# Cache compression moved into the steps of the prompt attention, and maxima for both kv heads in one operation

**Trace summary.** How to read it: one execution, slowest core, us unless ns; L and a number is a source line. 1 busy time by engine, 2 the same in 40 slices (tenths; PEclk the granted TensorE clock), 3 DMA queues, 4 the chain that set the end, 5 groups by cost and what they waited for, 6 DMA issues and landing times. The chain is left out here.

```text
span 2405.4 us, 37489 instructions
## 1 busy us (share of the span) xinstructions
PE 2023.9 (84%) x13405; PEld 1877.1 (78%) x13405; DVE 971.0 (40%) x2083; ACT 674.7 (28%) x1404; POOL 49.5 (2%) x89
## 2 busy tenths in 40 slices
PE   3987989885999677746786399999999999999895
PEld 3966878674999566625665299999999999999885
DVE  6214733216322255545554244333233322335645
ACT  4212501302223244413443333321011110213432
POOL 2000000000000000000001000000000000000000
PEclk9988999896999799978989599999999999999998
DMA  3110022314222111021111211111111111111112
GB/s 110 35 35 1 0 79 61 114 59 128 78 80 81 38 49 48 13 63 40 49 36 49 104 51 35 52 44 44 44 44 52 44 44 44 44 39 40 53 42 81
DMA packets 116351, 129.14 MB, mean 54 GB/s; under 512 B 16321, under 2 KB 96090, under 8 KB 115434
## 3 DMA queue, kind: packets, MB, share of 16 engines
q1 hardware_dynamic: 107674, 119.62, 15.9%
q10 hardware_dynamic: 8592, 8.42, 1.0%
HBM read 118.75 MB, written 13.44 MB: 55 GB/s over the span
## 5 line engine op out<-in xcount | busy, mean ns | idle before, releaser
L313 PE MATMUL banks<-normed_high,dense_high 128*128 128x344 f32 x1248 | 401.7, 322 | 18.1 <-DVE ple_result L2270 11.2
L314 PE MATMUL banks<-normed_low,dense_high 128*128 128x344 f32 x1248 | 399.6, 320 | 0.0
L315 PE MATMUL banks<-normed_high,dense_low 128*128 128x344 f32 x1248 | 399.4, 320 | 0.0
L313 PE MATMUL banks<-xn_high,dense_high 128*128 128x344 f32 x720 | 232.9, 323 | 33.6 <-DVE dense_low L305 25.3
L313 PEld LDWEIGHTS banks<-normed_high,dense_high 128*128 128x128 f32 x1248 | 235.3, 189 | 21.0 <-DVE ple_result L2270 13.3
L295 ACT ACTIVATE dense_high<-dense_raw 128x1024 fp32r<-128x1024 f32 (+1 forms) x92 | 90.3, 981 | 548.2 <-PE banks L315 493.3
L314 PEld LDWEIGHTS banks<-normed_low,dense_high 128*128 128x128 f32 x1248 | 235.2, 188 | 0.2
L315 PEld LDWEIGHTS banks<-normed_high,dense_low 128*128 128x128 f32 x1248 | 235.4, 189 | 0.0
L315 PE MATMUL banks<-xn_high,dense_low 128*128 128x344 f32 x720 | 231.6, 322 | 0.0
L314 PE MATMUL banks<-xn_low,dense_high 128*128 128x344 f32 x720 | 231.5, 322 | 0.0
L1406 PE MATMUL banks<-identity_sb,probs 128*128 128x128 f32 x528 | 92.0, 303 | 99.2 <-ACT probs L1463 69.5
(11 more groups left out here) (363 smaller groups left out, 3684.4 us busy)
## 6 DMA issues: line engine op xcount, KB each, us to landing
dense_raw<-in_w_gate_up SPq DMA_DIRECT2D x44, 512.0 KB, 3.6
cache_rows<-in_cache_cmp SPq DMA_DIRECT2D x256, 64.0 KB, 1.8
dense_raw<-in_w_down SPq DMA_DIRECT2D x16, 512.0 KB, 3.5
x_chunk<-in_x SPq DMA_DIRECT2D x8, 516.0 KB, 3.8
h<-in_x ACTq DMA_DIRECT2D x1, 4128.0 KB, 13.7
out_y<-result SPq DMA_DIRECT2D x8, 516.0 KB, 3.0
recurrent_raw<-in_w_feature SPq DMA_DIRECT2D x8, 512.0 KB, 3.5
query_raw<-in_w_feature SPq DMA_DIRECT2D x8, 512.0 KB, 3.6
```

Source lines behind the costliest of these rows:

```text
L313: self.nc.tensor.matmul(out, self.high[:, s, k], high[:, k, cols(g)], start=k == 0, stop=False)
L314: self.nc.tensor.matmul(out, self.high[:, s, k], low[:, k, cols(g)], start=False, stop=False)
L315: last = self.nc.tensor.matmul(out, self.low[:, s, k], high[:, k, cols(g)], start=False, stop=k == n - 1)
```

**Starting point.**

| | us |
|---|---|
| median of three runs | 2412.78 (2408.09 to 2413.82) |
| profiled execution | 2407.19 |
| its span, first to last instruction | 2405.4 |
| TensorE busy in the span | 2023.9 |
| VectorE busy | 971.0 |
| ScalarE busy | 674.7 |

**Task.**

```python
halves = kv.reshape(B, n_half, CMP_STRIDE, 2, N_KV_HEADS, HEAD_DIM)
h_lo = einsum('bnschd,csdf->bnchf', halves + posh[0], w1h[:, 0])
h_hi = einsum('bnschd,csdf->bnchf', halves + posh[1], w1h[:, 1])
hid = silu(h_lo[:, :-1] + h_hi[:, 1:])
kv_blocks = einsum('bnchf,cfd->bnchd', hid, w2)
...
s = where(mask, einsum('bqkgd,bnkd->bkgqn', q, k) * SCALE, NEG_INF)
o = einsum('bkgqn,bnkd->bqkgd', softmax(s) * mask, v)
```

**Modification.** The 16 steps of the cache compression no longer have a stage. Each is cut into three parts, and the 48 parts stand in the first 48 of 64 units of one attention stage, each ahead of the unit's own work on TensorE. Part 0 is the first unit's second group (24 matmuls) and the block rows of the step before, part 1 the first unit's first group and half of the next group (36), part 2 the rest (36). All parts write PSUM bank 7, and all attention products bank 6. The rows of a step are split in four chunks of 512 elements, two in part 0 of the step before, one in each of the others. Silu becomes a Tanh on ScalarE and one VectorE operation. Masks and maxima work on both heads at once. `weigh` comes ahead of the maxima on VectorE. The units go in another order, "slc" and "near" of the same tile behind each other, and the sums go back into the place of the queries.

Pages are loaded by fours in straight code. Four key slots are loaded along the steps of the values, the other four and five value slots after the last part; the attention stage ends when these have landed. `decode_scores` comes after all attention and loads value slots 5 and 6 ahead of the last four window keys, and slot 7 behind them. `decode_values` loads no pages; it brings back the gated rows of the recurrence, which `compress_prompt` has stored in HBM since their place is used. The clearing of semaphores that followed the compression now precedes `compress_prompt`. Some weights are laid out in another order on the host side of the inputs, and the rest of the diff places tiles over others.

```diff
+def load_four(sp, m, first, target, source, arrived):
+
+    registers = m.page_registers
+    if not registers:
+        registers += [sp.alloc_register(f"page_{k}") for k in range(CHUNK)]
+    sp.load(registers, m.table[0:1, bass.ds(first, CHUNK)])
+    for k, register in enumerate(registers):
+        page = page_number(sp, register)
+        sp.dma_start(target(k), source(page)).then_inc(arrived, 16)
+
...
+        for i in (7, 0, 6, 1, 5, 2, 4, 3):
+            first = max(0, i - WINDOW // P)
             units.append((g, i, "slc", 0, i + 1))
-            o = QT - 1 - i
-            first = max(0, o - WINDOW // P)
-            units.append((g, o, "near", first, o + 1 - first))
+            units.append((g, i, "near", first, i + 1 - first))
...
+        def chunks_of(u):
+
+            h, r = step_of(u)
+            if h + 1 >= STEPS:
+                return []
+            return [QUADS * (h + 1) + q for q in ((0, 1), (2,), (3,))[r]]
...
         @block.sync
         def _(sp):
-            for b in range(DEC - 1):
-                load_pages(sp, m, cache, b, m.slots[b], pages_in)
-            sp.wait_ge(pages_in, 16 * PAGES * (DEC - 1))
+            for i in range(QUADS, QUADS * STEPS):
+                sp.wait_ge(chunk_split, i - QUADS + 1)
+                load_raw(sp, m, i)
+                j = i - QUADS * (DEC + 2)
+                if 0 <= j < 4 * QUADS:
+                    if j == 0:
+                        sp.wait_ge(filled, 3 * DEC)
+                    load_slot_part(sp, m, m.dram["slc_k"], j // QUADS, m.key_slots[j // QUADS], j % QUADS, keys_in)
+            sp.wait_ge(filled, 3 * STEPS)
+            for b in range(4, DEC):
+                load_slot(sp, m, m.dram["slc_k"], b, m.key_slots[b], keys_in)
+            for b in range(VALUES_EARLY):
+                load_slot(sp, m, m.dram["slc_v"], b, m.value_slots[b], values_in)
+            sp.wait_ge(keys_in, 16 * PAGES * DEC)
+            sp.wait_ge(values_in, 16 * PAGES * VALUES_EARLY)
 
         @block.tensor
...
+            def compress(u):
+                h, r = step_of(u)
+                if h > STEPS or (h == STEPS and r):
+                    return
+                last = None
+                if r == 0:
+                    if h:
+                        pe.wait_ge(over_kept, 2 * h)
+                        pe.wait_ge(sum_ready, 2 * h)
+                    if h < STEPS:
+                        pe.wait_ge(chunk_split, QUADS * (h + 1))
+                        if h == DEC:
+                            pe.wait_ge(weights_split, 2)
+                        last = group(h, 0, 1, range(PAIRS))
+                    if h:
+                        blocks(h - 1)
+                    if h < STEPS:
+                        last.then_inc(filled, 1)
+                elif r == 1:
+                    pe.wait_ge(over_kept, 2 * h + 1)
+                    if h:
+                        pe.wait_ge(blocks_kept, h)
+                    group(h, 0, 0, range(PAIRS))
+                    group(h, 1, 1, range(4)).then_inc(filled, 1)
+                else:
+                    pe.wait_ge(sum_ready, 2 * h + 1)
+                    group(h, 1, 1, range(4, PAIRS))
+                    group(h, 1, 0, range(PAIRS)).then_inc(filled, 1)
...
-                if u >= 2:
-                    pe.wait_ge(weighed, u - 1)
-                o = m.bank[6 + u % 2]
+                if u >= 1:
+                    pe.wait_ge(weighed, u)
+                o = m.bank[6]
...
             for u in range(U + 1):
+                compress(u)
                 if u >= 1:
...
+            def split_high(i):
+                h, q = i // QUADS, i % QUADS
+                act.wait_ge(page_in[q], 16 * CHUNK * (h + 1))
+                if h >= 2:
+                    act.wait_ge(filled, 3 * (h - 1))
+                copy(chunk_of(m.rows_high, i), raw[q]).then_inc(chunk_high, 1)
...
+            def keep_over(h, f):
+                act.wait_ge(filled, 3 * h + 2 * f + 1)
+                n = 2 * h + f
+                if h and not f:
+                    act.wait_ge(blocks_done, h)
+                if n:
+                    act.wait_ge(sum_ready, n)
+                else:
+                    act.wait_ge(zeroed, 1)
+                for k in range(KVH):
+                    part = m.bank[7][:, 256:256 + width].rearrange("p (a k n) -> p a k n", a=PAGES, k=KVH)[:, :, k]
+                    last = copy(over_high[:, k, 0:n_half].rearrange("p (a n) -> p a n", a=PAGES), part)
+                last.then_inc(over_kept, 1)
+
+            def keep_blocks(h):
+                act.wait_ge(blocks_done, h + 1)
+                to = m.kc_cache[:, h] if h < DEC else m.vc_cache[:, h - DEC]
+                nc.scalar.activation(to, m.bank[7][:, 0:n_half], ACT.Copy, scale=0.5).then_inc(blocks_kept, 1)
+
+            def tanh(h, f):
+                act.wait_ge(sum_ready, 2 * h + f + 1)
+                nc.scalar.activation(gate_t[:, f], before[:, f], ACT.Tanh, scale=0.5).then_inc(tanh_ready, 1)
...
+            for i in range(QUADS):
+                split_high(i)
             for u in range(U + 1):
+                h, r = step_of(u)
+                if h < STEPS and r != 1:
+                    keep_over(h, r // 2)
+                if r == 0 and 0 < h <= STEPS:
+                    keep_blocks(h - 1)
+                for i in chunks_of(u):
+                    split_high(i)
                 if u < U:
                     exponentials(u, 0)
+                if h < STEPS and r:
+                    tanh(h, r - 1)
                 if u >= 1:
                     keep(u - 1, 1)
                 if u < U:
...
+            def split_low(i):
+                q = i % QUADS
+                dve.wait_ge(chunk_high, i + 1)
+                nc.vector.tensor_tensor(chunk_of(m.rows_low, i), raw[q], chunk_of(m.rows_high, i).bitcast(F32),
+                                        ALU.subtract).then_inc(chunk_split, 1)
+
+            def sums(h, f):
+                dve.wait_ge(filled, 3 * h + f + 2)
+                dve.wait_ge(over_kept, 2 * h + f + 1)
+                column = 2 * (h // DEC) + f
+                for k in range(KVH):
+                    part = m.bank[7][:, 0:width].rearrange("p (a k n) -> p a k n", a=PAGES, k=KVH)[:, :, k]
+                    last = nc.vector.scalar_tensor_tensor(
+                        out=before[:, f, k].rearrange("p (a n) -> p a n", a=PAGES), in0=part,
+                        scalar=m.hidden_bias[:, column:column + 1],
+                        in1=over_high[:, k, 1:n_half + 1].rearrange("p (a n) -> p a n", a=PAGES),
+                        op0=ALU.add, op1=ALU.add)
+                last.then_inc(sum_ready, 1)
+
+            def twice_silu(h, f):
+
+                dve.wait_ge(tanh_ready, 2 * h + f + 1)
+                if h:
+                    dve.wait_ge(blocks_done, h)
+                nc.vector.scalar_tensor_tensor(out=hidden[:, f], in0=gate_t[:, f], scalar=1.0, in1=before[:, f],
+                                               op0=ALU.add, op1=ALU.mult).then_inc(hidden_ready, 1)
+
+            def over_heads(mask):
+                return mask.rearrange("p (a w) -> p a w", a=1).to_broadcast([P, KVH, mask.shape[1]])
+
+            def maximum(u):
                 g, i, kind, first, tiles = units[u]
-                w, s = tiles * P, m.pair[k]
-                if k == 0:
-                    dve.wait_ge(scores_done, u + 1)
+                w, both = tiles * P, m.scores.rearrange("p (k w) -> p k w", k=KVH)
+                dve.wait_ge(scores_done, u + 1)
                 at = slice(w - P, w + BLOCKS) if is_near(u) else slice(w - P, w)
-                nc.vector.tensor_tensor(s[:, at], s[:, at], near_add[:, i] if is_near(u) else causal[:],
+                nc.vector.tensor_tensor(both[:, :, at], both[:, :, at], over_heads(near_add[:, i] if is_near(u) else causal[:]),
                                         ALU.add).then_inc(masked, 1)
...
+                    nc.vector.tensor_tensor(both[:, :, 0:P], both[:, :, 0:P], over_heads(beyond[:]),
+                                            ALU.add).then_inc(masked, 1)
+                dve.wait_ge(masked, sum(mask_steps(x) for x in range(u + 1)))
                 if is_near(u):
-                    nc.vector.tensor_reduce(top[:, u % 2, 1, k:k + 1], s[:, w:w + BLOCKS], AX.X, ALU.max)
-                nc.vector.tensor_reduce(top[:, u % 2, 0, k:k + 1], s[:, 0:w], AX.X, ALU.max).then_inc(max_ready, 1)
-                dve.wait_ge(max_ready, 2 * u + k + 1)
+                    nc.vector.tensor_reduce(top[:, u % 2, 1], both[:, :, w:w + BLOCKS], AX.X, ALU.max)
+                nc.vector.tensor_reduce(top[:, u % 2, 0], both[:, :, 0:w], AX.X, ALU.max).then_inc(max_ready, 1)
+                dve.wait_ge(max_ready, u + 1)
                 c = 1 + is_near(u)
-                nc.vector.tensor_scalar(bias[:, u % 2, 0:c, k], top[:, u % 2, 0:c, k], -SCALE, None,
+                nc.vector.tensor_scalar(bias[:, u % 2, 0:c], top[:, u % 2, 0:c], -SCALE, None,
```

(68 more changed lines are left out.)

421 lines of the change are left out of this document (146 added, 275 removed).

**Predicted.** Compression was taken as bound by TensorE, attention by a chain across engines. Savings of 55 us there, 16 in decode values and 2 in decode scores, together 73, gave 2334, as a median 2340; 8 in 10 range 2296 to 2394.

**After the run.** Change in run time: -2.8%.

Median **2343.3 us** (2339.6 to 2347.4, 4 runs) against 2413.3 (4 runs): ratio 0.9715, 95% interval 0.9693 to 0.9737. The profiled execution took 2341.9 us, its span 2340.1. The forecast was 2340; its sum, against a profiled execution, 2334.

The account below looks back on a forecast made before the run.

Parts of the forecast that it names:

- The units with a part: First 48 attention units: 10.2, 9.0 and 9.2 us with parts 0, 1 and 2; sixteen steps 459 us.
- the likeliest case: The prediction's own sum: compression work fills attention's holes, 73 us saved, 2340; chance 0.50, reaching from 2315 to 2362.
- The wait for hidden rows: Units with part 2: the next part 0's blocks wait for compression's hidden rows, 0.4 us.
- The last 16 units: Attention units without compression: 6.5 us each, 104 us in all.
- the two nearly cancel: Maxima for both heads, bare units: some 0.45 us saved on VectorE against lost overlap with the exponential, taken as nothing.
- The bound of 1 us worse: Maxima for both heads: the unfavourable bound per unit, an exponential with its accumulator; the other bound was 0.45 better.
- Decode scores: Stage of decode scores: 2 us saved, bounds 17 saved and 4 lost; value pages delay the last window keys 3.5 us.
- Decode values: Stage of decode values: TensorE's 16.9 us slot wait goes, the 2.1 MB gated copy is late next; 16 saved, bounds 10 and 17.
- TensorE never waiting: Rival for the 48 units with a part: 26.4 us a step, 37 us less, 2303; chance 0.17.
- Nothing overlapping: Rival: copies out of the shared banks sit in the chain, 10.7 us a unit, 2395; chance 0.16.
- Tanh loads nothing: ScalarE in compression: no table load was assumed; the rival that Tanh loads tables gave 2380, chance 0.06.
- SP as the bound: Rival: page loads on SP's queue, slower than before, hold attention's end and the window keys, 2424; chance 0.09.

Follow-up runs that it names:

- the run with six filling products: Changed kernel plus 6 identity products that nobody reads, ahead of the first turn of each of units 49 to 63: 2334.3 us (0.967).
- the serial run: Changed kernel with all 48 compression parts run first and the 64 attention units after them, on every engine: 2519.0 us (1.041).

**Why the prediction was right, and where it was not.**

*The units with a part* were the likeliest case's mechanism, and it held. Predicted to the end of the 48: 468 us from the stage's start (4 + 459 + 5); measured 460.5. Units behind part 0, 1 and 2 took 10.1, 9.0 and 9.0 for 10.2, 9.0 and 9.2, and moving the weighing showed that VectorE's order makes the waits. The wait for hidden rows was put at 0.4 a step and is 0.2. (ScalarE's share of part 0 adds up to 2.68, not 2.65, which changes nothing.)

*The last 16 units* are the step that failed: 6.5 us each was forecast, 7.6 came, 17 us. I took the operation for both heads at nothing, "because the two nearly cancel". Two things were wrong. The chain was added up without the turn between the copy and the waiting product, 0.53 by the prediction's own count: 6.4 and 0.5 is 6.9, and the run with six filling products, with the clock at 0.99, measured 6.9, its two delays included. The earlier trace rows hinted at it: 27.7 of the 99.2 us ahead of the transposes were ended by copies of turned tiles, while the prediction put them all down to exponentials. And the durations were those of the higher clock, while holes of 2.1 us on average (29.9 us in 14 waits of the bare units), for 1.7 in the kernel before, went with a clock of 0.86 in place of 0.93 to 0.95: 7 to 10.5 us. The bound of 1 us worse that I kept for the range would have been the better value.

*Decode scores*: 2 saved was forecast, 4.6 came. The 32 pages took 18.9 us, not 24, since the straight code of fours goes at 0.6 us a page and not at the 0.75 of the earlier trace rows. That the window keys would be waited for was right, at 14 us; that they could be had 9 us earlier I did not see.

*Decode values*: 16 was forecast, 11.9 came, inside its bounds. The wait for a last slot is gone. The 2.1 MB copy was not what was late: after the last rows are ready, at 1265.6, eight small stores and their way back take 5.7 us, where four took 4.2, and TensorE's products have 3.7 us of gaps put down to issue, which no run took apart.

What lies ahead of the stage became 4 us shorter, 1 of them clearing and masks. The stages behind the change, from the first instruction of `mix_features` on, took 1068.7 us for 1065.9, though their work is the same; in the eleven experiments, which do not touch them, they lie between 1066.6 and 1073.5, so 3 us say nothing of the change.

*Rivals.* TensorE never waiting (2303) is nearly what the moved weighing makes of the kernel, not what the change does. Nothing overlapping (2395) fell: the parts' bank costs at least 25 us when nothing lies between, and no wait for it is left when attention does. The rule of the Trainium skill, "Perfetto Trace Analysis", section Optimizing Tensor Performance, that independent groups should rotate through banks, agrees with the serial run; beside attention the trace shows its reason gone for the parts, since the next use of the bank comes after other matmuls, while for the products' one bank it survives as the 17 us of waits that an earlier weighing removes. Tanh loads nothing. Lines of ScalarE over the whole of attention:

```profile
L1423 ACT ACT_TABLE_LOAD x1 | 1.3, 1283 | 0.0
```

That is one load for 32 Tanh, 128 exponentials of this line and all copies. The Trainium skill, "ScalarE: Activation LUTs", section Table sets, has tanh in the set of exp, and the trace agrees. SP as the bound (2424) fell by its pace, 0.6 us a page against the 0.82 from which it would decide.

The two misses ran against each other in part: 8 us better in the first 48 units, 15 worse in the last 16 and the tail, 3 better and 4 worse in the decode stages, 3 worse in stages that did not change, 4 better ahead of them all. That makes 7 or 8, as 2341.9 against 2334 has it. That the median came within 3.3 us of 2340 is luck beyond that: 5.6 us were added for the median, and it lies 1.4 above the profiled execution.

**What to carry to other kernels.**

Where one stage's work is laid into the holes of another, look at what remains bare: a merged operation that costs nothing beside a part can lengthen the chain where none stands, and the price there is chain and clock. On an engine that runs in order, put first what another engine waits for (a weighing of 0.6 to 0.8 us ahead of chunks of the next step was worth some 27 us, behind the maxima it cost 165). When a queue is reordered, ask for each transfer when its reader is ready, not only whether the queue has time.

**What the runs showed that was not expected.**

The granted clock is part of the price of a hole. Bare units with 1.9 us of hole each ran at 0.86 to 0.89 of the higher level on average, their blocks at 6.35 us instead of 5.3; with 1.5 us of work that nobody reads in that hole they ran at 0.99 and the stretch, between 117.8 and 121.1 us long without it, took 110.6. Where TensorE waits 2.6 us in every unit though it has a part to do, the clock stood at 0.88; where it waits for next to nothing, at 1.00.
